# Transposes of normed tiles and of the projected u moved from TensorE to DMA in a decoder block on eight cores

## The chip, the cores and the metric

One Trainium2 chip, all 8 cores, the same program on each with its own two of the 16 sequences; the cores do not talk to each other. The metric is device time in microseconds (us) of the slowest core for one execution. Of TensorE's clock the traces give the granted share of full speed (1.00 is 2.4 GHz, 0.50 is 1.2 GHz).

## The reference, cut to what matters

Per token row of x (2048 tokens x 1024 per sequence):

```
h    = rmsnorm(x, norm_mix_g);  proj = h @ w_in          # q,k,v | u (512) | two gates (2 x 1024)
attn = softmax-merge of 3 dilated window groups (4 heads each, window/dilation = 128) @ w_attn_out
ssm  = GLU(gelu(S5 state-space scan of u) @ w_glu)
x    = x + (sigmoid(g0) * attn + sigmoid(g1) * ssm) @ w_out
h2   = rmsnorm(x, norm_ffn_g)
x    = x + (silu(h2 @ w_gate) * (h2 @ w_up)) @ w_down      # hidden width 2816
out  = rmsnorm(x, norm_final_g)
```

Matmuls contract over the partitions, so h and h2 (tokens on partitions after the norm) and u have to be transposed before they can be used.

## The kernel before, in words

All five engines run one hand-written program each (`pe_all`, `act_all`, `dve_all`, `pool_all`, `sp_all`), ordered by semaphores. In each the order is: attention of sequence 0 (`*_b`, q = 0), merge of sequence 0 (`*_d`), attention and merge of sequence 1, then the FFN (`*_ffn`) over both sequences in eight blocks of 512 tokens. An engine takes its instructions strictly in the written order, and a wait holds all that is behind it. SyncE (SP) issues nearly all loads and stores on one queue; POOL's queue carries the weights.

**h.** x comes in 32 tiles of 128 tokens (n = 0 to 31, 16 per sequence). For each: SP loads `xst` (`sp_a`), ACT squares and sums (`act_a`), DVE writes the normed bf16 tile `htm` (two buffers, `dve_a`, L524), TensorE transposes it in eight 128x128 pieces into PSUM bank 7 (`pe_a`, L534), and DVE copies the bank into its 128 columns of `H3`, the feature-major h of the current sequence (`dve_a_evac`, L540). For sequence 1 tiles 16 to 27 are made inside the merge of sequence 0, at the positions of `HOOKS` (load, norm) and `LATER` (transpose), as H3's columns come free: a merge block tb of 512 tokens reads H3 last in the gate matmuls counted by `d_g1`. Tiles 28 to 31 (`LATE`) are transposed in the first four iterations of the second attention.

**Attention.** `*_b` runs 48 iterations ix, one block of 128 queries each (16 per window group). PE makes scores, the transpose of q and k (L833), the transpose of the probabilities (L866), the projection of block ix + 3 (L813, L821) and pv of block ix - 1 (L885, L886). SP's iteration ix waits for block ix to be finished (which is engine iteration ix + 2), stores its state (L1258) and loads the state that block ix + 4 continues from (L1266). In the first sequence SP's iterations also carry the setup of the state-space matrices: stores (L461 to L468) and 16 small "Toeplitz" DMAs each time (`sp_mats_toeplitz`, L479), and two stores of a table `tang` that ACT makes (L374); after them the first loads of those matrices and tables (L768, L779).

**u.** `pe_c`, `act_c`, `dve_c` and `pool_c` are called twice per iteration with t = 2 ix and 2 ix + 1 and do what the tables say. `U_AT`: 16 projections of u (L617), copied by ACT into `Y`. `UT_AT`: eight transposes of eight 128x128 pieces each, Y to PSUM (L630), copied by DVE into `U` (L726). `GS_AT`: first use of U (L651), in the first sequence from ix = 30, in the second from ix = 26.

**Merge.** `*_d`: four blocks tb, in each eight steps dc of gate, attention and GLU matmuls (L1351 to L1381), with sigmoids on ACT (L1420 to L1424) and products on DVE, then the output projection of four tiles (L1396 to L1405), the residual add, and SP's store to `x1buf` (L1329).

**FFN.** Per block 22 steps of gate and up matmuls over `H2`, the feature-major h2 (L1651, L1658), then the down projection tile by tile (L1691, two halves of 22 matmuls per tile, three PSUM banks in turn). The next block's four tiles are loaded (`sp_f`), normed into `h2tm` (two buffers, `dve_f`, L1536), transposed on PE (`pe_f_tr`, L1543, bank 7) one ahead of each down tile, and copied by ACT into H2 (`act_f_evac`, L1549). The first block's four tiles are made inside the merge of sequence 1. SP loads the residual `xr` (L1558) and stores the result (L1570).

Of the kernel before, what the change touches and what calls it, by code (L numbers as in the profile page):

```python
# [20 lines left out]
NFC = DFF // 128  # L21
# [29 lines left out]
def build_program():  # L51
# [30 lines left out]
    with ExitStack() as top:  # L82
# [436 lines left out]
        def dve_a(e, n):  # L519
            p = n % 2  # L520
            e.wait_ge(sg["a_root"], n + 1)
            if n >= 2:
                e.wait_ge(sg["a_tr"], n - 1)
            e.scalar_tensor_tensor(out=htm[p][:], in0=xst[n % 4][:], scalar=rs[p][:, 0:1], in1=gain0[:], op0=ALU.mult, op1=ALU.mult).then_inc(sg["a_normed"], 1)  # L524

# [41 lines left out]
        UT_AT = [{2 * (20 + o): o for o in range(8)}, {44 + o: o for o in range(8)}]  # L567
# [34 lines left out]
        def t_bank(q, o):  # L602
            return bC[1] if q == 0 else bC[o % 2]


        def pe_c(e, q, t):
            if t in U_AT[q]:
                i = U_AT[q][t]
                if i == 0:
                    e.wait_ge(sg["wu_in"], 16 * (q + 1))  # L610
                    e.wait_ge(sg["a_evac"], 16 * (q + 1))
# [7 lines left out]
            if t in UT_AT[q]:  # L619
                o = UT_AT[q][t]  # L620
                if o == 0:
                    e.wait_ge(sg["c_u"], q * 16 + 16)
                if q == 0 and o >= 1:
                    e.wait_ge(sg["c_ucopy"], q * 8 + o)
                if q == 1 and o >= 2:
                    e.wait_ge(sg["c_ucopy"], q * 8 + o - 1)
                for gl in range(4):
                    for k in range(2):
                        o_ = (gl * 2 + k) * 128
                        ins = e.transpose(bfv(t_bank(q, o))[:, o_:o_ + 128], YF[:, o * 4 + gl, k, :], identb[:])  # L630
                ins.then_inc(sg["c_utr"], 1)
            if t in GS_AT[q]:
# [3 lines left out]
                if o == 0:  # L636
                    e.wait_ge(sg["c_ucopy"], q * 8 + 8)
# [47 lines left out]
        def act_c(e, q, t):  # L685
# [8 lines left out]
            if t in YO_AT[q]:  # L694
                o = YO_AT[q][t]
                if o == 0:
                    e.wait_ge(sg["c_utr"], q * 8 + 8)
# [12 lines left out]
        def dve_c(e, q, t):  # L710
# [12 lines left out]
            if t in UT_AT[q]:  # L723
                o = UT_AT[q][t]
                e.wait_ge(sg["c_utr"], q * 8 + o + 1)
                e.tensor_copy(out=U[:, o * 1024:(o + 1) * 1024], in_=bfv(t_bank(q, o))[:, :]).then_inc(sg["c_ucopy"], 1)  # L726
# [30 lines left out]


# [42 lines left out]
        def pe_b(e, q):  # L801
            N0 = q * NBLK

            def proj(ix):
# [3 lines left out]
                e.wait_ge(sg["a_evac"], 16 * q + min(ix + 1, 16))  # L808
# [100 lines left out]
            for ix in range(NBLK):  # L909
# [7 lines left out]
                if q == 1 and ix < 4:  # L917
                    pe_a(e, LATE + ix)
# [112 lines left out]
        def dve_b(e, q):  # L1031
# [81 lines left out]
            for ix in range(NBLK):  # L1113
# [10 lines left out]
                if q == 1 and ix < 4:  # L1124
                    dve_a_evac(e, LATE + ix)
                    if ix < 3:
                        dve_a(e, LATE + ix + 1)
# [114 lines left out]
        def sp_b(e, q):  # L1242
# [3 lines left out]
            if q == 0:  # L1246
                sp_a(e, 4)
                sp_a(e, 5)
                sp_setup_in2(e)
                for t in range(6, 11):  # L1250
                    sp_a(e, t)
            for ix in range(NBLK):
# [14 lines left out]
                if q == 0:  # L1267
                    if ix + 11 < 16:
                        sp_a(e, ix + 11)
                    sp_setup_out(e, ix)  # L1270
                if ix in C_FIRST[q]:
# [6 lines left out]
        def sp_setup_out(e, ix):  # L1278
# [4 lines left out]
            if ix in TOUT_AT:  # L1283
# [9 lines left out]
        LATER = [{pos: 15 + k for k, pos in enumerate(if_next) if k >= 1},  # L1293
                 {pos: k for k, pos in enumerate([(2, 3), (2, 5), (2, 7), (3, 1)])}]
# [12 lines left out]
        def sp_d(e, q):  # L1307
# [11 lines left out]
            for tb in range(4):  # L1319
                for dc in range(8):  # L1320
                    if (tb, dc) in HOOKS[q]:
                        front(e, HOOKS[q][(tb, dc)])
                for i in range(4):
                    tt = tb * 4 + i
                    n = q * 16 + tt
                    if q == 0 and tb == 3:
                        front(e, LATE + i)
# [7 lines left out]
        def pe_d(e, q):  # L1335
            later = pe_a if q == 0 else pe_f_tr
            for tb in range(4):
                tsl = slice(tb * 512, (tb + 1) * 512)
                for dc in range(8):
# [43 lines left out]
                    if (tb, dc) in LATER[q]:  # L1383
                        later(e, LATER[q][(tb, dc)])
                if tb == 0:
                    e.wait_ge(sg["wos_in"], 16 * (q + 1))
                for i in range(4):
# [20 lines left out]
                    if tb == 3 and (4, i) in LATER[q]:  # L1408
                        later(e, LATER[q][(4, i)])

        def act_d(e, q):
            front = act_a if q == 0 else act_f
            for tb in range(4):
                for dc in range(8):
# [12 lines left out]
                    if q == 1 and (tb, dc) in LATER[q]:  # L1427
                        act_f_evac(e, LATER[q][(tb, dc)])
# [4 lines left out]
        def dve_d(e, q):  # L1433
            front = dve_a if q == 0 else dve_f
            for tb in range(4):
                for dc in range(8):
# [15 lines left out]
                    if q == 0 and (tb, dc) in LATER[q]:  # L1452
                        dve_a_evac(e, LATER[q][(tb, dc)])
                for i in range(4):
# [7 lines left out]
                    if tb == 3 and (4, i) in HOOKS[q]:  # L1462
                        front(e, HOOKS[q][(4, i)])
                        dve_a_evac(e, LATER[q][(4, i)])
# [62 lines left out]
        def dve_f(e, n):  # L1527
# [10 lines left out]
        def pe_f_tr(e, n):  # L1538
            e.wait_ge(sg["f_normed"], n + 1)
            if n >= 1:  # L1540
                e.wait_ge(sg["f_evac"], n)
            for kc in range(8):
                ins = e.transpose(bfv(banks[7])[:, kc * 128:(kc + 1) * 128], h2tm[n % 2][:, kc * 128:(kc + 1) * 128], identb[:])  # L1543
            ins.then_inc(sg["f_tr"], 1)

        def act_f_evac(e, n):
            i = n % 4
            e.wait_ge(sg["f_tr"], n + 1)
            e.activation(out=H2[:, :, i * 128:(i + 1) * 128], in_=bfv(banks[7]).rearrange("p (k t) -> p k t", k=8), func=AF.Copy).then_inc(sg["f_evac"], 1)  # L1549

        def sp_ffn(e):
# [8 lines left out]
            for blk in range(NB):  # L1560
# [15 lines left out]
        def act_ffn(e):  # L1576
# [7 lines left out]
            for blk in range(NB):  # L1584
# [10 lines left out]
                for i in range(4):  # L1595
                    if more:
                        act_f_evac(e, nn + i)
                        if i + 2 < 4:
# [247 lines left out]
```

## Time and profile before

| | us |
|---|---|
| timed runs (3): median, lowest, highest | 2180.77, 2131.84, 2455.74 |
| the profiled execution | 2128.63 |
| its span (core 4, the slowest), other cores | 2127.1, 2113.8 to 2126.6 |
| granted TensorE clock, mean per core | 0.974 to 0.978 |

The span runs from the first to the last instruction of the slowest core; what lies around it is 1.5 us. The busy time of an engine is the time in which it executes; issuing a DMA, waiting and branching are not in it. Matmul records are pipelined and overlap, so the time a group costs is read from the start of the next one.

### The profile page before, as it was taken

Reading aid. Unit: us, or ns where it says so; the run is one execution under the profiler, and the core shown is the slowest. Engines: PE = TensorE matmul, PEld = TensorE weight load, DVE = VectorE, ACT = ScalarE, POOL = GpSimd, SP = SyncE. Lnnn points to the kernel's source line nnn. Section 1 sums busy time; section 2 is a strip of 40 time slices with the busy share of each in tenths; the row PEclk is TensorE's granted clock in tenths of the full one; section 3 lists DMA queues with packets and bytes.
Section 4 is the critical chain, followed back from the end, with each engine's and each line's share of the span. In section 5 each row is a group of like instructions: output and inputs, shape, how many; then the busy total and the mean of one; then the engine's idle time right before and its main releaser. Section 6 shows DMA issues by size and latency. Waiting matters only on the chain.

```text
span 2127.1 us, 37363 instructions; the slowest of 8 cores (2113.8 to 2127.1 us)
## 1 busy us (share of the span) xinstructions
PE 1963.3 (92%) x11880; PEld 1037.2 (49%) x11880; DVE 955.7 (45%) x1986; ACT 902.7 (42%) x1752; POOL 356.6 (17%) x645
## 2 busy tenths in 40 slices
PE   3888668699998999869999999999999999999998
PEld 2555446444444667644444444444444444444443
DVE  4984748545555548754454323232323232222312
ACT  3756538725445656872243132232324232323311
POOL 1655636300001235640000200000000000000000
PEclk9999879899999999989999999999999999999999
DMA  7525367662333333665234892020111112020201
GB/s 175 156 70 137 104 176 215 165 125 89 119 129 105 106 85 110 192 131 129 70 119 119 163 202 102 11 81 29 70 50 60 60 40 80 21 99 21 79 1 60
DMA packets 83068, 215.50 MB, mean 101 GB/s; under 512 B 15424, under 2 KB 39232, under 8 KB 78784
## 3 DMA queue, kind: packets, MB, share of 16 engines
q1 hardware_dynamic: 73600, 166.45, 23.4%
q0 software_dynamic: 9280, 46.66, 12.7%
q8 instruction: 103, 1.69, 0.3%
q14 instruction: 85, 0.70, 0.1%
HBM read 205.48 MB, written 57.39 MB: 124 GB/s over the span
## 4 chain that ended last, share of the span: by engine, by line
PE 76%; DVE 6%; issue 5%; DMA 5%; ACT 4%; SPq 2%; POOL 1%; DVEq 0%; ACTq 0%; POOLq 0%
PE bank L1658 14%; PE bank L1651 14%; PE bank L1691 14%; PE bank L1351 5%; PE bank L1356 5%; PE bank L813 4%; PE bank L1405 4%; PE bank L617 2%; PE bank L1381 2%; PE bank L1376 2%; PE bank L821 2%; DMA wg<-wqkv 1%; PE bank L1369 1%; SPq L479 1%; DMA xst<-x 1%
## 5 line engine op out<-in xcount | busy, mean ns | idle before, releaser
L1651 PE MATMUL bank<-h2fm,wgu 128*128 128x512 bf16 x1408 | 332.6, 379 | 0.0
L1658 PE MATMUL bank<-h2fm,wgu 128*128 128x512 bf16 x1408 | 332.6, 379 | 0.0
L1630 DVE TENSOR_TENSOR actb<-silu,bank 128x512 bf16<-128x512 f32 x176 | 121.0, 687 | 424.9 <-PE bank L1658 412.4
L1691 PE MATMUL bank<-wd,actb 128*128 128x512 bf16 x1342 | 294.2, 379 | 0.1
L1592 ACT ACTIVATE silu<-bank 128x512 f32<-128x512 f32 x176 | 105.1, 597 | 407.2 <-PE bank L1651 405.8
L1651 PEld LDWEIGHTS bank<-h2fm,wgu 128*128 128x128 bf16 x1408 | 137.8, 98 | 166.1
L1658 PEld LDWEIGHTS bank<-h2fm,wgu 128*128 128x128 bf16 x1408 | 137.7, 98 | 166.2
L813 PE MATMUL bank<-wg,h_fm 128*128 128x512 bf16 x768 | 192.9, 396 | 12.7 <-DMA wg<-wqkv 10.9
L1691 PEld LDWEIGHTS bank<-wd,actb 128*128 128x128 bf16 x1342 | 130.2, 98 | 152.1 <-issue 0.2
L967 ACT ACTIVATE prob<-bank,ob 128x256 bf16<-128x256 f32 (+1 forms) x384 | 136.5, 427 | 111.7 <-DVE ob L1059 86.9
L1517 ACT ACTIVATE junkf<-xr 128x1024 bf16<-128x1024 f32 x32 | 33.8, 1057 | 226.1 <-DVE xr L1610 226.1
L1351 PE MATMUL bank<-h_fm,dpw 128*128 128x512 bf16 x512 | 124.3, 387 | 3.8 <-ACT sA L1420 3.6
L813 PEld LDWEIGHTS bank<-wg,h_fm 128*128 128x128 bf16 x768 | 87.5, 122 | 78.4 <-issue 25.1
L1356 PE MATMUL bank<-h_fm,dpw 128*128 128x512 bf16 x512 | 122.1, 382 | 0.0
L821 PE MATMUL bank<-wg,h_fm 128*128 128x256 bf16 x768 | 102.6, 278 | 18.4 <-DVE qkT L1039 15.3
L821 PEld LDWEIGHTS bank<-wg,h_fm 128*128 128x128 bf16 x768 | 82.9, 120 | 47.1 <-issue 30.9
L1610 DVE TENSOR_TENSOR xr<-bank,xr 128x512 f32<-128x512 f32 x64 | 43.9, 689 | 137.3 <-PE bank L1691 128.8
L1059 DVE CUSTOM_DVE_ANT_0 bank<-bank,smask,st 128x128 f32<-128x128 f32 (+1 forms) x256 | 87.4, 402 | 19.7 <-PE bank L855 13.3
L1167 POOL TENSOR_TENSOR rp<-q,ropec 128x128 f32<-128x128 f32 x96 | 61.2, 637 | 206.4 <-ACT qktm L951 205.3
L1443 DVE TENSOR_TENSOR sE<-sE,bank 128x512 f32<-128x512 f32 x64 | 44.0, 687 | 93.4 <-ACT sE L1424 93.4
L1405 PE MATMUL bank<-wos,mrg 128*128 128x512 bf16 x384 | 84.2, 379 | 0.0
L1351 PEld LDWEIGHTS bank<-h_fm,dpw 128*128 128x128 bf16 x512 | 49.6, 99 | 64.7 <-issue 11.4
(197 smaller groups left out, 2847.9 us busy)
## 6 DMA issues: line engine op xcount, KB each, us to landing
xst<-x SPq DMA_DIRECT2D x32, 512.0 KB, 7.5
xres<-x SPq DMA_DIRECT2D x32, 512.0 KB, 5.4
x1buf<-xres SPq DMA_DIRECT2D x32, 512.0 KB, 3.6
xf<-x1buf SPq DMA_DIRECT2D x32, 512.0 KB, 4.1
xr<-x1buf SPq DMA_DIRECT2D x32, 512.0 KB, 3.3
out<-xr SPq DMA_DIRECT2D x32, 512.0 KB, 2.6
maty<-ssm_mats SPq DMA_DIRECT2D x16, 896.0 KB, 6.3
dpw<-wdp POOLq DMA_DIRECT2D x8, 1664.0 KB, 14.0
```

Of the source, the lines that this page charges most:

```text
L813: ins = e.matmul(bQK[:, :], lhsT=hblk[:, kc, :], rhs=W3[:, kc, 0:512], start=kc == 0, stop=kc == 7)
L821: ins = e.matmul(bV, lhsT=hblk[:, kc, :], rhs=W3[:, kc, 512:768], start=kc == 0, stop=kc == 7)
L967: ins = e.activation(out=prob[ix % 2][:, h * 256:(h + 1) * 256][:, cols], in_=bS2[par][:, (h // 2) * 256:(h // 2 + 1) * 256][:, cols], fun ...
L1059: ins = e.tensor_tensor_reduce(out=seen, in0=seen, in1=smask[:, lo:256], scale=-0.125, scalar=first, op0=ALU.add, op1=ALU.min, accum_out=o ...
L1351: ins = e.matmul(bG0[:, :], lhsT=W[:, kc, cs], rhs=H3[:, kc, tsl], start=kc == 0, stop=kc == 7)
L1356: ins = e.matmul(bG1[:, :], lhsT=W[:, 8 + kc, cs], rhs=H3[:, kc, tsl], start=kc == 0, stop=kc == 7)
L1405: ins = e.matmul(bO[2 * (i % 2) + half][:, :], lhsT=MG3[:, kc, i * 128:(i + 1) * 128], rhs=WO3[:, kc, half * 512:(half + 1) * 512], start= ...
L1592: e.activation(out=silu[m % 2][:], in_=banks[m % 2][:, :], func=AF.Silu).then_inc(sg["f_silu"], 1)
L1630: e.tensor_tensor(out=AC3[:, c, :], in0=silu[m % 2][:], in1=banks[2 + m % 2][:, :], op=ALU.mult).then_inc(sg["f_act"], 1)
L1651: ins = e.matmul(banks[m % 2][:, :], lhsT=W[:, kc, cs], rhs=H2[:, kc, :], start=kc == 0, stop=kc == 7)
L1658: ins = e.matmul(banks[2 + m % 2][:, :], lhsT=W[:, 8 + kc, cs], rhs=H2[:, kc, :], start=kc == 0, stop=kc == 7)
L1691: ins = e.matmul(bF[k % 3][:, :], lhsT=AC3[:, c, i * 128:(i + 1) * 128], rhs=WDF[c][:, half * 512:(half + 1) * 512], start=c == 0, stop=c ...
```

## The change

Three sets of transposes leave TensorE and become `dma_start_transpose` on SP's queue, 128 x 1024 bf16 each, from SBUF to SBUF: normed tiles 16 to 31 of h (`sp_a_turn`, straight into H3), all 32 normed tiles of h2 (`sp_f_turn`, into H2), and the 16 eighths of u (`sp_u_turn`, Y into U). With them go their PSUM copies on DVE and ACT. The transposes of tiles 0 to 15 stay on TensorE. A norm that reuses a buffer now waits for the DMA that read it to land (`aT0_in`, `aT1_in`, `fT0_in`, `fT1_in`), and PE waits for landed DMAs (`wait_h`, `uT_in`) where it waited for a copy. `UT_AT` is now keyed by SP's iteration. SP issues the turns of a merge block behind the x loads of that block and ahead of its x1 stores.

```diff
         def dve_a(e, n):
             p = n % 2
             e.wait_ge(sg["a_root"], n + 1)
-            if n >= 2:
+            if n >= 18:
+                e.wait_ge(sg[f"aT{p}_in"], 16 * ((n - 18) // 2 + 1))
+            elif n >= 2:
                 e.wait_ge(sg["a_tr"], n - 1)
...
+        def sp_a_turn(e, n):
+            e.wait_ge(sg["a_normed"], n + 1)
+            e.wait_ge(sg["d_g1"], 8 * ((n - 16) // 4 + 1))
+            tt = n % 16
+            e.dma_start_transpose(out=H3[:, :, tt * 128:(tt + 1) * 128], in_=htm[n % 2][:]).then_inc(sg[f"aT{n % 2}_in"], 16)
+
+        def wait_h(e, q, ix):
+            if q == 0:
+                e.wait_ge(sg["a_evac"], min(ix + 1, 16))
+            else:
+                for p in range(2):
+                    if min(ix, 15) >= p:
+                        e.wait_ge(sg[f"aT{p}_in"], 16 * ((min(ix, 15) - p) // 2 + 1))
...
-        UT_AT = [{2 * (20 + o): o for o in range(8)}, {44 + o: o for o in range(8)}]
+        UT_AT = [{19 + o: o for o in range(8)}, {21 + o // 2: 2 * (o // 2) for o in range(8)}]
...
                 if o == 0:
-                    e.wait_ge(sg["c_ucopy"], q * 8 + 8)
+                    e.wait_ge(sg["uT_in"], 16 * 8 * (q + 1))
...
+        def sp_u_turn(e, q, o):
+            if o == 0:
+                e.wait_ge(sg["c_u"], 16 * (q + 1))
+            e.dma_start_transpose(out=U[:, o * 1024:(o + 1) * 1024].rearrange("p (i m) -> p i m", i=8),
+                                  in_=Y[:, o * 1024:(o + 1) * 1024]).then_inc(sg["uT_in"], 16)
...
-                e.wait_ge(sg["a_evac"], 16 * q + min(ix + 1, 16))
+                wait_h(e, q, ix)
...
-                if q == 1 and ix < 4:
-                    pe_a(e, LATE + ix)
...
+            if q == 1:
+                for i in range(4):
+                    sp_a_turn(e, LATE + i)
             for ix in range(NBLK):
...
                     sp_setup_out(e, ix)
+                if ix in UT_AT[q]:
+                    sp_u_turn(e, q, UT_AT[q][ix])
+                    if q == 1:
+                        sp_u_turn(e, q, UT_AT[q][ix] + 1)
                 if ix in C_FIRST[q]:
...
                     if (tb, dc) in HOOKS[q]:
-                        front(e, HOOKS[q][(tb, dc)])
+                        k = HOOKS[q][(tb, dc)]
+                        front(e, k)
+                        if q == 1 and k >= 1:
+                            sp_f_turn(e, k - 1)
+                if q == 1 and tb == 2:
+                    sp_f_turn(e, 3)
+                if q == 0 and tb >= 1:
+                    for i in range(4):
+                        sp_a_turn(e, 12 + 4 * tb + i)
+                        if tb == 3:
+                            front(e, LATE + i)
                 for i in range(4):
...
-                    if q == 0 and tb == 3:
-                        front(e, LATE + i)
...
             if n >= 2:
-                e.wait_ge(sg["f_tr"], n - 1)
+                e.wait_ge(sg[f"fT{p}_in"], 16 * (n // 2))
...
+        def sp_f_turn(e, n):
+            i = n % 4
             e.wait_ge(sg["f_normed"], n + 1)
+            if n >= 4 and i == 0:
+                e.wait_ge(sg["f_up"], NFC * (n // 4))
+            e.dma_start_transpose(out=H2[:, :, i * 128:(i + 1) * 128], in_=h2tm[n % 2][:]).then_inc(sg[f"fT{n % 2}_in"], 16)
...
                         sp_f(e, 4 * (blk + 1) + i)
+                    sp_f_turn(e, 4 * (blk + 1))
+                    sp_f_turn(e, 4 * (blk + 1) + 1)
...
                     e.dma_start(out=out[rows_of(n), :], in_=xr[n % 2][:]).then_inc(sg[f"out{n % 2}_out"], 16)
+                    if more and i < 2:
+                        sp_f_turn(e, 4 * (blk + 1) + 2 + i)
                     if i + 2 < 4:
                         rr_load(n + 2)
...
-                e.wait_ge(sg["f_evac"], 4 * blk + 4)
+                for p in range(2):
+                    e.wait_ge(sg[f"fT{p}_in"], 16 * 2 * (blk + 1))
```

Left out of the diff are the removed functions `pe_f_tr` and `act_f_evac`, the removed calls of these, of `pe_a` and of `dve_a_evac` for the tiles named above, the removed u transposes on PE and their copies on DVE, and `act_c`'s wait before it overwrites Y, which goes from `c_utr` to `uT_in`.

## Rows read from the trace of the kernel before

**Rows 1.** The page: busy time, share of the span and instructions of the engines.

```profile
PE 1963.3 (92%) x11880; PEld 1037.2 (49%) x11880; DVE 955.7 (45%) x1986; ACT 902.7 (42%) x1752; POOL 356.6 (17%) x645
```

**Rows 2.** Stretches: us, then busy time of PE, PEld, DVE, ACT, POOL, clock, DMA.

```profile
415.00:665.00 250.00, 242.96 (x1182) 111.72 (x1183) 132.39 (x187) 109.44 (x174) 1.59 (x3) 0.98 0.42 118
...
666.00:820.00 154.00, 147.28 (x1383) 102.14 (x1381) 80.22 (x290) 90.50 (x245) 53.69 (x148) 0.99 0.31 86
...
955.00:1195.00 240.00, 238.74 (x1119) 107.94 (x1118) 114.95 (x167) 78.22 (x122) 5.89 (x11) 0.99 0.42 109
...
1200.00:2127.00 927.00, 919.89 (x4428) 423.59 (x4426) 250.07 (x360) 269.39 (x426) 12.15 (x23) 1.00 0.22 66
```

**Rows 3.** The chain that ended last, first sequence, 205 to 310 us.

```profile
216.65 0.55 PE bank L630 x8
...
232.26 0.85 PE bank L630 x8
...
239.87 0.55 PE bank L630 x8
...
261.35 0.32 SPq L374
...
303.76 3.66 DMA tab<-ssm_tab
```

**Rows 4.** Groups of instructions: busy us, mean ns, idle before; last row of tile h2tm.

```profile
L630 PE MATMUL bank<-identb,Y 128*128 128x128 bf16 x128 | 11.1, 237 | 0.0
...
L540 DVE COPY h_fm<-bank 128x1024 bf16<-128x1024 bf16 x32 | 21.8, 682 | 13.1 <-PE bank L534 13.1
...
L1549 ACT ACTIVATE h2fm<-bank 128x1024 bf16<-128x1024 bf16 x32 | 32.3, 1009 | 10.6 <-PE bank L1543 10.6
...
L1543 PE MATMUL bank<-identb,h2tm x224: 219/219/219, 1271.4 to 1996.3; 128*128 128x128 bf16 x112
```

**Rows 5.** TensorE in order of time, a down phase: start us, us, instruction.

```profile
1407.21 0.61 PE L1543 MATMUL bank<-identb,h2tm 128*128 128x128 bf16 x8
...
1407.66 9.66 PE L1691 MATMUL bank<-wd,actb 128*128 128x512 bf16 x44
```

**Rows 6.** TensorE in order of time, last block of the first merge.

```profile
655.51 0.61 PE L534 MATMUL bank<-identb,htm 128*128 128x128 bf16 x8 [2.05 <-DVE h_fm L540]
```

**Rows 7.** DMA issues of lines L479 and L1258: ns min/median/max; us to landing.

```profile
L479 SPq DMA_DIRECT2D ssm_mats<-kpad x128: 543/595/1476, 112.4 to 302.5; - x128
...
DMA to landing us min/median/max: 2.0/2.3/10.3
...
L1258 SPq DMA_DIRECT2D att<-ob x64: 319/320/875, 61.8 to 862.5; - x64
...
DMA to landing us min/median/max: 1.7/2.0/12.0
```

**Rows 8.** The page: a DMA queue, its packets, MB, share of 16 engines.

```profile
q1 hardware_dynamic: 73600, 166.45, 23.4%
```

**Rows 9.** In order of time, second attention: SyncE's queue, then TensorE.

```profile
805.67 0.32 SPq L1266 DMA_DIRECT2D st<-att  x1
...
819.97 0.32 SPq L1266 DMA_DIRECT2D st<-att  x1
...
822.24 1.06 PE L651 MATMUL bank<-U,matg 128*128 128x128 bf16 x16
```

**Rows 10.** SyncE's queue and DVE in order of time, the same down phase.

```profile
1404.36 0.32 SPq L1558 DMA_DIRECT2D xr<-x1buf  x1
...
1411.64 0.34 SPq L1570 DMA_DIRECT2D out<-xr  x1
...
1392.25 1.28 DVE L1536 SCALAR_TENSOR_TENSOR h2tm<-xf,frs,gain 128x1024 bf16<-128x1024 f32 x1 [0.17 <-DVE frs L1532]
...
1412.68 0.69 DVE L1610 TENSOR_TENSOR xr<-bank,xr 128x512 f32<-128x512 f32 x1 [1.11 <-PE bank L1691]
```

**Rows 11.** TensorE in order of time, first merge, a step dc.

```profile
497.52 1.89 PE L1351 MATMUL bank<-h_fm,dpw 128*128 128x512 bf16 x8 [1.40 <-ACT sA L1420]
```

More of the change, by code:

```diff
@@ L600, in u_bank @@
             return bC[1] if q == 0 else bC[i % 2]
-        def t_bank(q, o):
-            return bC[1] if q == 0 else bC[o % 2]
         def pe_c(e, q, t):
@@ L610, in pe_c @@
                     e.wait_ge(sg["wu_in"], 16 * (q + 1))
-                    e.wait_ge(sg["a_evac"], 16 * (q + 1))
+                    wait_h(e, q, 15)
                 if q == 0 and i >= 1:
@@ L618, in pe_c @@
                 ins.then_inc(sg["c_uproj"], 1)
[L619 to L631, printed above, removed]
             if t in GS_AT[q]:
@@ L696, in act_c @@
                 if o == 0:
-                    e.wait_ge(sg["c_utr"], q * 8 + 8)
+                    e.wait_ge(sg["uT_in"], 16 * 8 * (q + 1))
                 for i in range(2):
@@ L722, in dve_c @@
                 ins.then_inc(sg["c_scan"], 1)
[L723 to L726, printed above, removed]
             if t - 1 in GS_AT[q]:
@@ L1123, in dve_b @@
                 dve_c(e, q, 2 * ix)
[L1124 to L1127, printed above, removed]
+                if q == 1 and ix < 3:
+                    dve_a(e, LATE + ix + 1)
                 if q == 0:
@@ L1292, in build_program @@
                  {pos: k for k, pos in enumerate([(2, 1), (2, 3), (2, 5), (2, 7)])}]
-        LATER = [{pos: 15 + k for k, pos in enumerate(if_next) if k >= 1},
-                 {pos: k for k, pos in enumerate([(2, 3), (2, 5), (2, 7), (3, 1)])}]
         def pool_d(e, q):
@@ L1335, in pe_d @@
         def pe_d(e, q):
-            later = pe_a if q == 0 else pe_f_tr
             for tb in range(4):
@@ L1382, in pe_d @@
                     ins.then_inc(sg["d_zb"], 1)
-                    if (tb, dc) in LATER[q]:
-                        later(e, LATER[q][(tb, dc)])
                 if tb == 0:
@@ L1407, in pe_d @@
                             ins.then_inc(sg["d_o"], 1)
-                    if tb == 3 and (4, i) in LATER[q]:
-                        later(e, LATER[q][(4, i)])
         def act_d(e, q):
@@ L1426, in act_d @@
                         front(e, HOOKS[q][(tb, dc)])
-                    if q == 1 and (tb, dc) in LATER[q]:
-                        act_f_evac(e, LATER[q][(tb, dc)])
             if q == 0:
@@ L1451, in dve_d @@
                         front(e, HOOKS[q][(tb, dc)])
-                    if q == 0 and (tb, dc) in LATER[q]:
-                        dve_a_evac(e, LATER[q][(tb, dc)])
                 for i in range(4):
@@ L1463, in dve_d @@
                         front(e, HOOKS[q][(4, i)])
-                        dve_a_evac(e, LATER[q][(4, i)])
         NB = NF4 // 4
@@ L1534, in dve_f @@
             if n >= 2:
-                e.wait_ge(sg["f_tr"], n - 1)
+                e.wait_ge(sg[f"fT{p}_in"], 16 * (n // 2))
             e.scalar_tensor_tensor(out=h2tm[p][:], in0=xf[p][:], scalar=frs[p][:, 0:1], in1=gain1[:], op0=ALU.mult, op1=ALU.mult).then_inc(sg["f_normed"], 1)
-        def pe_f_tr(e, n):
+        def sp_f_turn(e, n):
+            i = n % 4
             e.wait_ge(sg["f_normed"], n + 1)
[L1540 to L1549, printed above, removed]
+            if n >= 4 and i == 0:
+                e.wait_ge(sg["f_up"], NFC * (n // 4))
+            e.dma_start_transpose(out=H2[:, :, i * 128:(i + 1) * 128], in_=h2tm[n % 2][:]).then_inc(sg[f"fT{n % 2}_in"], 16)
         def sp_ffn(e):
@@ L1595, in act_ffn @@
                 for i in range(4):
-                    if more:
-                        act_f_evac(e, nn + i)
-                        if i + 2 < 4:
-                            act_f(e, nn + i + 2)
+                    if more and i + 2 < 4:
+                        act_f(e, nn + i + 2)
                     norm_back(4 * blk + i)
@@ L1660, in pe_ffn @@
                 if blk == 0:
-                    pe_f_tr(e, 4)
                     for c in range(NFC):
@@ L1678, in pe_ffn @@
                     n = 4 * blk + i
-                    if more and n >= 1:
-                        pe_f_tr(e, 4 * (blk + 1) + i)
                     for half in range(2):
```

## The prediction, on record before the change was run

> **What bounds the kernel now.** I read the page's busy times first, then the stretches, then the chain of work that ended last, then the removed instructions as groups and in TensorE's own order of time, and last SyncE's queue with its issue and landing times.
>
> TensorE (PE) is busy 92% of the span [rows 1], but not evenly. By stretches [rows 2]: in the FFN (1200 to 2127 us) it works 919.9 of 927 us at the full granted clock, and in the merge stage of either sequence (415 to 665, 955 to 1195 us) 243 of 250 and 238.7 of 240. There a PE instruction less is time less. In the second sequence's attention it is 147.3 of 154 us up to the point where u is transposed (820 us). The first sequence's attention is another matter: the chain of waits goes through PE, ACT and POOL until about 261 us, and from 261.35 (SP stores the table `tang`) to 303.76 (the first table load) it lies on SyncE's queue, one issue behind the other [rows 3]. That stretch is set by how fast SP issues.
>
> **What the change takes off PE.** A normed tile or an eighth of u costs eight 128x128 transposes. Their records are 219 ns (h2) to 237 ns (u) long, but they are pipelined [rows 4]; what one group takes from PE's order is seen where the next one starts: 1407.21 to 1407.66, so 0.445 us [rows 5].
>
> - FFN: 28 tiles (x224 records [rows 4]), 28 x 0.445 = 12.5 us. PE has no hole here, so all of it counts if H2 is filled in time.
> - Merge of sequence 1: the tiles 0 to 3 of the FFN, 4 x 0.445 = 1.8 us.
> - Merge of sequence 0: tiles 16 to 27, 12 x 0.445 = 5.3 us, and the wait before tile 27, whose bank the copy on DVE had not yet emptied: 2.05 us [rows 6]. Together 7.4. The copy goes too, so nothing stands behind that wait; the next matmuls write other banks.
> - Start of the second attention: tiles 28 to 31, 4 x 0.445 = 1.8 us.
> - u of sequence 1: 8 x 0.445 = 3.6 us, in iterations where PE is the bound.
> - u of sequence 0: eight groups, but the chain holds three, 0.55 + 0.85 + 0.55 = 2.0 us [rows 3]. The others lie beside ACT, POOL or SP.
>
> Sum 29.1 us. DVE loses 16 copies into H3 and 16 into U of 0.68 us each, ACT 32 of 1.01 us [rows 4]; in the stretches of [rows 2] neither engine is busy above 53%, so I cost this at nothing. Were they the bound, it would be a gain, not a loss.
>
> **What it adds.** 16 tiles of h, 32 of h2 and 16 eighths of u make 64 transposing DMAs of 128x1024 bf16 (256 KB each), all on SP's queue. The trace has no such DMA, so two prices are open.
>
> Issue time on SP, x. Below: 0.32 us, a plain store of 128 rows [rows 7]. Above: the Toeplitz DMA of 64 pieces takes 0.595 [rows 7]; a tile cut into 256-byte pieces has 1024 of them, and if time went by pieces that is 16 x 0.595 = 9.5 us. The medians of the two kinds are 0.32 and 0.595 for 132 and 16 to 32 KB, so bytes don't set them and the near end is the likelier; I take twice the Toeplitz row, x = 1.2.
>
> Time to landing, y. Below: 2.0 us, the store of attention state. Above: 73600 packets took 23.4% of 16 engines' span [rows 8], 0.108 us each; 1024 packets over 16 engines are 6.9 us, on the 2.0 of a small DMA 8.9. The nearest rows (2.0 and 2.3 us [rows 7]) speak for the low part; I take y = 4.
>
> Now each place. *u of sequence 0*: the turns stand in SP's iterations 19 to 26. The first four fall before 261.35, where SP waits for ACT's `tang` and has some 10 us to spare. The last four stand in the SP-bound stretch: 4 x 1.2 = 4.8 us, in full. Everything behind them (state loads, the Toeplitz and table DMAs) moves by as much, and DVE and PE wait for these. *u of sequence 1*: two turns in each of the iterations 21 to 24, behind that iteration's state load. The first pair can go at 806.0, the last pair at 820.3 [rows 9]; landing at 820.3 + 2 x 1.2 + 4 = 826.7. PE's first use of U starts at 822.24 [rows 9] and now waits for it: 4.5 us, with the scores and pv of all later blocks behind it on PE. *Tiles 28 to 31*: SP stands in front of the first attention store until tile 31 is normed; that store's buffer is wanted two iterations later, so nothing, and so are DVE's new waits for a landed turn two tiles back (11 us apart in the merge). *Merges*: the turns come behind the x loads and ahead of the x1 stores, which wait for the output projection anyway; nothing. *FFN*: DVE's third and fourth norm wait for the first two turns; these go at f_up's end, about 1387.4, and land by 1393.8, against a norm at 1392.25, while PE has three banks of 4.75 us each before it needs one back, 1402: hidden. Between out store and xr load SP issues a turn; the load moves by 1.2 us and DVE's use of it at 1412.68 is 5 us behind its landing (issue at 1404.36, 3.3 us). The last turn goes at 1412.0 and lands by 1417.2 (out store at 1411.64 [rows 10]), against the next block at about 1426: 8 us of cover, and 1 us per block and us beyond it, seven times. State loads behind turns in the ring: 1.0 us in all. New costs 4.8 + 4.5 + 1.0 = 10.3.
>
> **The sum.** 29.1 - 10.3 = 18.8 us off. The profiled execution took 2128.6 us (span 2127.1, 1.5 around it): 2109.8, say 2110. The three timed runs have a median of 2180.8, 52 us above the profiled execution, and their lowest is 2131.8; I forecast an execution like the profiled one.
>
> A rule that speaks against the change: the Trainium skill, *VectorE: DVE Perf Modes*, section "The three transpose paths", gives 1309 ns for a 128x128 bf16 transpose by DMA against 390 for TensorE's, and the rules of that page prefer TensorE where PSUM is a fit destination. Its 390 is not what this trace shows (0.056 us of PE per transpose in a row of eight). No run here shows a DMA transpose yet; if its 1309 held eight times per tile, one after the other, a tile would take an estimated 10.5 us, beyond the bound of the rows, and the time would lie near 2213 us.
>
> **Rivals.** *A. The turn is slow in SP's queue* (the other side). One mechanism: each turn holds the queue for s us, on SP or in the ring behind it. Place: the four in the first sequence's SP-bound stretch and the eight of u in the second, which start at 806.0 and are needed at 822.24. Cost 4s + (8s + 4 - 16.2) = 12s - 12.2, against 29.1 of gain; it decides from s = 3.4 us. With s = 5: 47.8, so 2128.6 - 29.1 + 47.8 = 2147. For it: no row shows this instruction, 5 lies inside the row bounds (0.32 to 9.5), and eight column blocks are eight patterns. Against: the longest of 128 Toeplitz issues is 1.48 us [rows 7]. At the upper bound, 9.5, it would be 2128.6 - 29.1 + 101.8 = 2201.
>
> *B. All is hidden*: x near 0.4 and y near 2, the u wait vanishes (820.3 + 0.8 + 2 = 823.1, 0.9 us) and the SP stretch pays 1.6. 2128.6 - 29.1 + 2.5 = 2102. For it: the queue's own rows. Against: a new price at its lowest bound on both counts.
>
> *C. The change doesn't relieve PE outside the FFN*: in the merges and attention another engine takes over each freed slot (ACT's sigmoids, held up by an x load). Then 12.5 + 1.8 stay, against 10.3 of cost: 2125. For it: PE waits for ACT's `sA` there, once for 1.40 us [rows 11] and once for 1.57. Against: PE stands at 97 to 99% there.
>
> **How the numbers follow.** Forecast 0.45; A 0.29 (of which 0.17 ends over 2% slower, s above some 7, and 0.12 between); B 0.17; C 0.09. What a measurement of this kernel can tell from no change is about 2%, 43 us. The full 29.1 us is 1.4%, so faster by over 2% needs what no step holds: 0.03, inside B's share, for gains I don't see. Slower by over 2% is A's far part, 0.17. Within 2%: 0.80. Range: low end 2097, B and some 5 us; high end 2165, A with s = 6.5.
>
> **What would show it.** PE's L1543 and L630 gone and L534 down to 128 records; in a down phase the L1691 groups following at 9.50 instead of 9.94 us; in the FFN no PE idle before L1651. The turn's rows on SP: about 1.2 us each with 4 to landing; over 3.4 the forecast is wrong in sign. The wait of PE for the first use of U in sequence 1: 4.5 us. The stretch from the `tang` store to the first table load: 42.4 us now, 47 then. If blocks of the FFN begin with a wait on a turn, the cover of 8 us was wrong.

## The result, and the profile after

Two of the six executions of each kernel fell in a slower state of the chip, in which the cores of one die show a lower clock, and are left out of all ratios. The other four of the changed kernel have a median of 2122.7 us, those of the kernel before, run beside them, 2132.0. The ratio is 0.9958, 95% interval 0.9941 to 0.9974: 8.9 us less (5.5 to 12.6). That is inside 2%, in the direction and the range of the forecast, and less than half of the 18.8 us forecast.

The page of the profiled execution, beside [rows 1] and [rows 8]; its slowest core is core 5, before it was core 4, so rows in order of time below are of core 4 in both:

```profile
span 2121.1 us, 36294 instructions; the slowest of 8 cores (2104.3 to 2121.1 us)
...
PE 1941.2 (92%) x11368; PEld 1010.3 (48%) x11368; DVE 937.0 (44%) x1954; ACT 872.6 (41%) x1720; POOL 353.8 (17%) x645
...
q1 hardware_dynamic: 141184, 183.23, 28.7%
```

TensorE has 512 instructions less (64 groups of eight), DVE and ACT 32 copies less each, and SyncE's queue carries 67,584 packets more: 1056 for each of the 64 turns.

The turns themselves, with the tiles h, h2 (both of core 5) and U; after the line, issue in ns min/median/max:

```profile
L533 SPq DMA_TRANSPOSE h_fm<-htm x16: 1217/1218/1667, 505.1 to 693.3; - x16
...
DMA to landing us min/median/max: 2.8/2.8/9.3
```

```profile
L1547 SPq DMA_TRANSPOSE h2fm<-h2tm x32: 1216/1343/5443, 1099.8 to 1985.7; - x32
...
DMA to landing us min/median/max: 2.8/3.6/9.7
```

```profile
L760 SPq DMA_TRANSPOSE U<-Y x16: 1215/1283/2932, 229.8 to 824.4; - x16
...
DMA to landing us min/median/max: 2.8/3.3/7.9
```

So x is 1.2 to 1.3 us where I took 1.2, and y is 2.8 to 3.6 where I took 4. These prices were good. The sum was not, so the places have to be read one by one. I cut the span of each core at the first or last start of the same lines (u projection, first use of U, gate matmuls, output projection, first FFN matmul) and took the mean over the eight cores. The third column is the profiled pair; the last takes, in each stretch, the mean over all profiled executions of this study with the same code there (3 to 10 of them), less the same mean for the old code. Where a stretch of the attention has no edit of its own, the kernels are grouped by how the u of its sequence is turned.

| stretch | forecast | after less before | same code, means |
|---|---|---|---|
| start to the first u projection (no edit) | 0 | +2.3 | +1.0 |
| last u projection to first use of U, sequence 0 | +4.8 - 2.0 = +2.8 | +4.6 | 86.9 - 83.0 = +3.9 |
| from there to the first merge | 0 | +0.5 | +0.4 |
| first merge | -7.4 | -4.6 | 242.0 - 246.4 = -4.4 |
| start of attention 2 to last u projection | -1.8 | +1.2 | 129.8 - 130.7 = -0.9 |
| from there to first use of U, sequence 1 | -3.6 + 4.5 = +0.9 | +0.4 | 27.1 - 26.6 = +0.5 |
| from there to the second merge | +1.0 | +1.1 | +0.8 |
| second merge | -1.8 | -1.3 | 238.4 - 240.6 = -2.2 |
| FFN to the end | -12.5 | -12.1 | 919.7 - 931.7 = -12.0 |
| sum | -18.8 | -7.9 | -12.9 |

The FFN gave what was forecast. What is missing sits in three places: the first merge, the start of the second attention, and the first sequence's SP-bound stretch.

**FFN.** A down phase of four tiles begins at 1385.02 and the next block's matmuls at 1423.00: 37.98 us, 9.50 per tile, as forecast, against 9.94 with the transposes. DVE waits for a landed turn, as in the last row here (on core 5 for 13.5 us in seven waits), while PE never does:

```profile
1385.02 38.15 PE L1689 MATMUL bank<-wd,actb 128*128 128x512 bf16 x176
...
1423.00 1.89 PE L1652 MATMUL bank<-h2fm,wgu 128*128 128x512 bf16 x8
```

```profile
1388.08 1.28 DVE L1539 SCALAR_TENSOR_TENSOR h2tm<-xf,frs,gain 128x1024 bf16<-128x1024 f32 x1 [0.86 <-DMA h2fm<-h2tm]
```

The stretches of core 4 beside [rows 2] say the same of the FFN (second row): PE busy 906.41 us where it was 919.89, and idle 7.6 of 914 us. The first row is the first merge, and comes below.

```profile
415.00:665.00 250.00, 241.83 (x1108) 107.38 (x1109) 127.93 (x181) 112.62 (x181) 3.35 (x7) 0.97 0.53 135
...
1200.00:2114.00 914.00, 906.41 (x4199) 410.61 (x4197) 250.26 (x359) 243.18 (x398) 8.79 (x17) 1.00 0.27 74
```

**The SP-bound stretch.** SyncE's queue on core 4, beside the first and last of [rows 3]:

```profile
260.69 0.32 SPq L374 DMA_DIRECT2D ssm_tab<-tang  x1
...
261.54 2.94 SPq L760 DMA_TRANSPOSE U<-Y  x1
...
271.60 1.26 SPq L760 DMA_TRANSPOSE U<-Y  x1
...
285.63 1.32 SPq L760 DMA_TRANSPOSE U<-Y  x1
...
294.02 1.27 SPq L760 DMA_TRANSPOSE U<-Y  x1
...
308.73 0.87 SPq L783 DMA_DIRECT2D tab<-ssm_tab  x2
```

Four turns, as forecast, but the first stands directly behind two stores of 1 MB each and holds the queue for 2.94 us (2.9 on all eight cores). The four take 6.8 us here and 7.6 in the mean of the eight cores, where 4.8 was costed. From the `tang` store to the first table load the eight cores need 47.4 us in the mean, against 41.0 before. On core 4 it is 48.0, from issue to issue, where it was 41.9; the forecast had 47 for 42.4, which counts to the load's own start. Ahead of the store the forecast held: from the last u projection to it there are 50.3 us, before 52.5, so taking the three groups of transposes out of the chain gave 2.2 us, for a forecast of 2.0. PE's first use of U now also waits for the last turn, 0.7 to 2.3 us over the cores:

```profile
298.27 1.86 PE L653 MATMUL bank<-U,matg 128*128 128x128 bf16 x16 [2.20 <-DMA U<-Y]
```

**The first merge.** The wait of 2.05 us before tile 27 [rows 6] is gone with its tile. The waits of PE there are now these (us in total, times, longest):

```profile
PE bank L1363 <- ACT sA L1428: 1.7, 9, 0.2
...
PE bank L1409 <- DVE mrg L1455: 0.8, 4, 0.2
```

Nine times, and in a fixed pattern: in each of the last three blocks, ahead of the fourth, sixth and eighth gate step, each time after a step in which ACT has also normed a tile. In order of time:

```profile
615.75 1.89 PE L1363 MATMUL bank<-h_fm,dpw 128*128 128x512 bf16 x8
...
621.71 1.89 PE L1363 MATMUL bank<-h_fm,dpw 128*128 128x512 bf16 x8 [0.19 <-ACT sA L1428]
...
627.32 1.89 PE L1363 MATMUL bank<-h_fm,dpw 128*128 128x512 bf16 x8
```

A step that waits lasts 621.71 - 615.75 = 5.96 us, one that doesn't 627.32 - 621.71 = 5.61. The wait is written as 0.19, but it costs 0.35: the idle time is counted from the end of the last matmul, and matmuls that follow without a gap overlap by 0.16. ACT's row of work in the next such step:

```profile
627.58 0.60 ACT L1432 ACTIVATE sE<-bank 128x512 f32<-128x512 f32 x1 [1.56 <-PE bank L1393]
628.08 1.05 ACT L510 ACTIVATE junk<-xst 128x1024 bf16<-128x1024 f32 x1
629.02 0.19 ACT L510 ACTIVATION_READ_ACCUMULATOR junk<-xst 128x1 f32 x1
629.35 1.28 ACT L515 ACT_TABLE_LOAD   x1
630.64 0.29 ACT L515 ACTIVATE ss<-ss,cst 128x1 f32<-128x1 f32 x1
631.03 0.20 ACT L517 ACTIVATE rs<-ss 128x1 f32<-128x1 f32 x1
631.25 1.28 ACT L1428 ACT_TABLE_LOAD   x1
632.54 0.60 ACT L1428 ACTIVATE sA<-bank 128x512 f32<-128x512 f32 x1
```

From `sE` to the next `sA` ACT waits for nothing: square, table load, two short activations, table load back, sigmoid. `sA` ends at 633.14 and frees a bank that PE, done with the step before, wants at 632.9. Before, the eight transposes (0.445 us) stood on PE within this span, between two gate steps, and gave ACT the time. ACT's share of the whole merge, 112.6 of 250 us in the stretches above, shows nothing of this. The trace of the kernel before did show it, on core 1, in the one such step that had no transposes ahead of it: 486.86 - 480.90 = 5.96 us, with the same small wait.

```profile
480.90 1.89 PE L1351 MATMUL bank<-h_fm,dpw 128*128 128x512 bf16 x8
486.86 1.89 PE L1351 MATMUL bank<-h_fm,dpw 128*128 128x512 bf16 x8 [0.18 <-ACT sA L1420]
```

In the mean of the eight cores, the part behind the last gate step (two tiles and the wait, forecast 2.9 us) got 3.6 us shorter. The part ahead of it, with the other ten tiles (forecast 4.5), gave 1.0.

**The start of the second attention.** PE's first u projection needs `wus`, which POOL fetches in iteration 3. Before, and after:

```profile
706.57 1.92 PE L617 MATMUL bank<-wus,h_fm 128*128 128x512 bf16 x8 [0.94 <-DMA wus<-wu]
```

```profile
706.06 1.92 PE L632 MATMUL bank<-wus,h_fm 128*128 128x512 bf16 x8 [2.55 <-DMA wus<-wu]
```

Here the wait grew by 1.6 us, about the 1.8 us of transposes taken out ahead of it. But this pair overstates it, since in the kernel before the load happened to land early, 7.7 us after its issue on core 4 where it took 9.2 in the changed kernel. Over the executions with the same code PE gets to the first u projection 1.5 us earlier than before (37.9 us from the end of the merge for 39.4) and waits 0.5 us longer for `wus` (2.4 for 1.9).

### The profile page after: what moved, and what is told of

The parts are those of the page before. It is cut to its first block, busy times and chain, and to the rows that moved or that the text cites. A ratio compares the mean times of both kernels' runs of the same rounds, so it can differ in the third digit from the quotient of the medians.

```text
span 2121.1 us, 36294 instructions; the slowest of 8 cores (2104.3 to 2121.1 us)
## 1 busy us (share of the span) xinstructions
PE 1941.2 (92%) x11368; PEld 1010.3 (48%) x11368; DVE 937.0 (44%) x1954; ACT 872.6 (41%) x1720; POOL 353.8 (17%) x645
## 3 DMA queue, kind: packets, MB, share of 16 engines
q1 hardware_dynamic: 141184, 183.23, 28.7%
## 4 chain that ended last, share of the span: by engine, by line
PE 73%; DVE 6%; ACT 6%; DMA 5%; issue 5%; SPq 3%; POOL 1%; DVEq 0%; ACTq 0%; POOLq 0%
PE bank L1652 14%; PE bank L1659 14%; PE bank L1689 14%; PE bank L1363 5%; PE bank L1368 4%; PE bank L1415 4%; PE bank L817 4%; PE bank L632 2%; PE bank L1393 2%; PE bank L1388 2%; PE bank L825 2%; DMA wg<-wqkv 1%; PE bank L1381 1%; PE bank L870 1%; SPq L479 1%
## 5 line engine op out<-in xcount | busy, mean ns | idle before, releaser
L1061 DVE CUSTOM_DVE_ANT_0 bank<-bank,smask,st 128x128 f32<-128x128 f32 (+1 forms) x256 | 87.6, 403 | 27.1 <-PE bank L859 15.1
```

What stands on the lines that cost most here:

```text
L1061: ins = e.tensor_tensor_reduce(out=seen, in0=seen, in1=smask[:, lo:256], scale=-0.125, scalar=first, op0=ALU.add, op1=ALU.min, accum_out=o ...
```

## The experiments

All ratios are to the kernel before, timed beside each set (1 to 4, 5 to 8, 9 to 11); the changed kernel itself was not timed again beside the later ones. The stretches are the means over eight cores of one profiled execution.

**1 to 4: the parts alone, and one load moved.** `e1_ffn_only` turns only h2 by DMA; the h and u parts of the diff are undone. In short:

```diff
-            if q == 1:
-                for i in range(4):
-                    sp_a_turn(e, LATE + i)
...
-                if ix in UT_AT[q]:
-                    sp_u_turn(e, q, UT_AT[q][ix])
-                    if q == 1:
-                        sp_u_turn(e, q, UT_AT[q][ix] + 1)
```

> Only the 32 normed tiles of the FFN are turned by DMA; tiles 16 to 31 of h and u stay on TensorE as before. Theory S (the gain is lost at single places, not in the FFN): the FFN gives 12.1 us and the second merge 1.3, so 13 us less than before, ratio about 0.994, which is more than the whole change gave (9 us). Rival C (contention: 64 turns of many small packets slow other transfers everywhere, each part falls short in the same proportion): half of the 64 turns, so about half of 9 us, ratio 0.998.

Measured: 0.9949 (0.9931 to 0.9966). The FFN stretch is 919.7 and the second merge 238.3, both as in the changed kernel; the first merge has its old 245.9. The h2 part is worth what it was forecast to be worth, and that alone is as much as the whole change. Rival C, contention everywhere, asked for 0.998.

`e2_h_and_ffn` undoes only the u part.

> The change without its u part: u is transposed on TensorE as before. Theory S: the u part alone costs 4 to 6 us (turn issues in the stretch of the first sequence that SyncE's queue sets, and the wait for U in the second), so 15 us less than before, ratio 0.993, with the first merge 4 to 5 us shorter and the start of the second attention not shorter, as it ends at the load of wus. Rival C: between half and the whole of 9 us, ratio 0.996 to 0.997.

Measured: 0.9933 (0.9904 to 0.9962). First merge 241.8: the same 4.4 us as with u's turns, so u's turns have no part in what is missing there. The u stretch of sequence 0 is back at 82.8 us.

`e3_u_only` has u's turns, and h and h2 on TensorE.

> Only u is turned by DMA, in both sequences; h and h2 stay on TensorE. Theory S: slower than before by 4 to 6 us, ratio 1.002 to 1.003: the stretch from the tang store to the first table load 48 to 49 us instead of 42.4, and a wait of 3 us for U in the second sequence against 3.6 us of transposes saved. Rival C: a quarter of the turns, a quarter of the gain, ratio 0.999.

Measured: 1.0025 (1.0009 to 1.0041): slower than before. The u stretch of sequence 0 is 86.9, as in the changed kernel. The cost belongs to the places of u's turns and not to the number of transfers, which here is a quarter.

`e4_wus_early` is the changed kernel with POOL's second `wus` load one iteration earlier:

```diff
-                if q == 1 and ix == 3:
+                if q == 1 and ix == 2:
```

> The changed kernel with POOL's second load of wus one iteration earlier (iteration 2 instead of 3), nothing else. Theory S: in the changed kernel TensorE reaches the first u projection of the second sequence before this load has landed (wait 2.5 to 3.5 us, 0.9 to 1.6 in the kernel before), which hides what the four removed transposes gave; loaded some 4 us earlier the wait goes and the kernel gets 2 to 3 us shorter than the change, ratio to before about 0.9945. Rival C: no difference from the change, 0.9958.

Measured: 0.9948 (0.9931 to 0.9965). On core 4 POOL issues the load at 690.26 where it was 696.40, and PE starts without a wait:

```profile
701.42 1.92 PE L632 MATMUL bank<-wus,h_fm 128*128 128x512 bf16 x8
```

The stretch is 127.8 us against 130.4. The ratios don't part this kernel from the changed one; the stretch does.

**5 to 8: the moves together and one by one.** `e5_no_u_wus_early` is e2 with the `wus` load moved.

> The change without its u part and with the load of wus one iteration earlier. Theory S: 0.9933 of the run without u, less 2.7 us for the wait for wus: 0.992 of the kernel before, the fastest so far, and the time to the first u projection about 131.5 us in the mean of the cores. Rival (the two changes overlap, or POOL is held up by the earlier load): 0.993.

Measured: 0.9892 (0.9869 to 0.9914), 2110.8 us: 23 us less than before, and more than the 0.992 expected. The stretch in which the load stands is 2.0 us shorter than in e2, which is a quarter of the step between the two ratios; the rest of that step is not explained.

`e6_u0_early` sends the turns of sequence 0 two at a time in iterations 19 to 22, ahead of the SP-bound stretch:

```diff
-        UT_AT = [{19 + o: o for o in range(8)}, ...
+        UT_AT = [{19 + o // 2: 2 * (o // 2) for o in range(8)}, ...
```

> The changed kernel with the eight turns of u of the first sequence two at a time in SyncE's iterations 19 to 22, so that all are issued before the tang store. Theory Q (the turns cost what they add to SyncE's own order of issues behind the tang store): the stretch from the last u projection to the first use of U gets 3 to 5 us shorter (87.2 to about 83.5 in the mean of the cores), ratio to before 0.9940. Rival P (they cost through the DMA ring and through PE's and DVE's lost order, wherever they stand): the stretch stays within 1 us of 87.2 and the ratio at 0.9958.

Measured: 0.9922 (0.9899 to 0.9944). The stretch falls from 87.2 to 83.0, where it was with the transposes on PE. SyncE's queue of core 4 shows where the turns went: 11 us of issues before the `tang` store, nearly all in time for which SP had waited for ACT.

```profile
224.47 2.69 SPq L760 DMA_TRANSPOSE U<-Y  x2
...
253.23 2.66 SPq L760 DMA_TRANSPOSE U<-Y  x2
...
257.26 0.38 SPq L374 DMA_DIRECT2D ssm_tab<-tang  x1
...
299.34 0.86 SPq L783 DMA_DIRECT2D tab<-ssm_tab  x2
```

Store to load is 42.1 us on core 4, where it was 41.9 before the change. The stretch is back at its old length and not 2.0 us below it: the store comes 51.3 us after the last u projection in the mean (50.3 in the changed kernel, 52.5 before), and store to load takes 42.1 for the old 41.0. So even well placed, these eight turns only draw level with the transposes.

`e7_u1_early` starts the pairs of sequence 1 one iteration sooner, 20 to 23:

```diff
-..., {21 + o // 2: 2 * (o // 2) for o in range(8)}]
+..., {20 + o // 2: 2 * (o // 2) for o in range(8)}]
```

> The changed kernel with the turns of u of the second sequence in SyncE's iterations 20 to 23 instead of 21 to 24. Theory L (the wait of 2.6 to 3.7 us for U is the landing of the last pair, nothing else): one iteration of 4.1 to 4.8 us earlier it is gone, ratio to before 0.9945. Rival (SyncE's queue is full there, each pair takes 2.6 us of an iteration, and state loads come late instead): no gain, 0.9958, with waits for st.

Measured: 0.9913 (0.9892 to 0.9934). The wait for U, in the changed kernel

```profile
822.17 1.05 PE L653 MATMUL bank<-U,matg 128*128 128x128 bf16 x16 [3.12 <-DMA U<-Y]
```

and 2.6 to 3.7 us over the cores, is gone:

```profile
817.91 1.06 PE L653 MATMUL bank<-U,matg 128*128 128x128 bf16 x16
```

The stretch falls from 27.0 to 23.8. Against the 26.6 of the transposes that is 2.8 us less, where 3.6 was forecast for them. The ratio is lower than the 0.9945 expected, by more than these 3.2 us.

`e8_all_early` has the three moves at once.

> The changed kernel with all three moves: wus one iteration earlier, the turns of u of the first sequence in iterations 19 to 22, those of the second in 20 to 23. Theory: the gains add, 2.7 + 4 + 3 us off the changed kernel, ratio to before about 0.9915, level with the version that leaves u on TensorE. Rival: u on DMA stays a loss and this is slower than 0.992.

Measured: 0.9910 (0.9888 to 0.9932), stretches 83.9, 128.6 and 23.8. Each of the three places keeps most of its own gain, and yet the kernel is only level with e7: the ratios are too wide to add such terms. It is also not shown to be level with e5 (0.9892), which leaves u on TensorE.

**9 to 11: u of one sequence by DMA, ACT's share, and the load in the old kernel.** `e9_u1_only_dma` has h and h2 by DMA, u by DMA only in sequence 1 (iterations 20 to 23), and the `wus` load early:

```diff
-        UT_AT = [{19 + o: o for o in range(8)}, ...
+        UT_AT = [{2 * (20 + o): o for o in range(8)}, {}]
+        SPU_AT = {20 + o // 2: 2 * (o // 2) for o in range(8)}
```

> h and h2 by DMA, u by DMA only in the second sequence (iterations 20 to 23), u of the first sequence on TensorE, wus one iteration earlier. Theory: the second sequence's u is worth its 2.8 us on DMA once it lands in time, the first sequence's is not, because that stretch is set by SyncE's queue: 2.8 us below the version with all u on TensorE, ratio to before about 0.988, the fastest. Rival: with SyncE's turns the attention loses it again, ratio 0.989 to 0.990.

Measured: 0.9901 (0.9886 to 0.9916), 2110.8 us. That is the rival's number and not the 0.988 of the theory: level with e5 and ahead of both kernels. The stretch before the first use of U did get shorter (24.3 us for 26.6 in e5), but the whole kernel does not show it.

`e10_short_square` is the changed kernel with ACT's square over 64 of 1024 columns, for the tiles from 16 on:

```diff
-            e.activation(out=junk[:], in_=xst[n % 4][:], func=AF.Square, ...
+            w = 64 if n >= 16 else D
+            e.activation(out=junk[:, 0:w], in_=xst[n % 4][:, 0:w], func=AF.Square, ...
```

> The changed kernel, but ACT's sum of squares for tiles 16 to 31 runs over 64 of the 1024 columns (the norm of the second sequence is then not the reference's), which takes about 0.9 us off ACT per norm. Theory A (in the merge of the first sequence ACT's norm, two table loads and three sigmoids now outlast a TensorE step, and TensorE waits some 0.2 us for sA nine times): these waits go, the first merge gets 1.5 to 2 us shorter (241.6 to about 240), nothing else moves. Rival (TensorE waits for something else that is put down to ACT): the merge stays at 241.6.

Measured: 0.9924 (0.9906 to 0.9942). The square takes 0.25 us for 1.05:

```profile
623.07 0.25 ACT L511 ACTIVATE junk<-xst 128x64 bf16<-128x64 f32 x1
```

On core 4 no wait for `sA` is left and every gate step behind the first lasts 5.61 us, while DVE's four waits of 0.2 us (`mrg`) stay. The first merge takes 237.6 us, where the changed kernel takes 241.6 and all kernels with the full square 242.0 in the mean. That is 4.0 to 4.4 less, more than the 1.5 to 2 expected. It can be read off. On core 4 nine steps at 0.35 are 3.2, and the first step is 0.4 shorter. Over the eight cores the gate steps of the last three blocks last 3.7 us more than 5.61 each in the changed kernel and 0.3 us more in this one, and the first step gives 0.6. So ACT was the bound of these nine steps.

`e11_before_wus_early` is the kernel before with the `wus` load moved, the one-line edit of e4.

> The kernel before with the load of wus one iteration earlier, nothing else. Theory M (the load hid the removed transposes): here TensorE waits only 0.9 to 1.6 us for wus, so at most 1.3 us are won, ratio 0.9994, less than half of what the same move gave the changed kernel (2.7 us). Rival: the same 2.7 us, so the move has nothing to do with the change.

Measured: 0.9995 (0.9982 to 1.0007), which leaves room for a gain of 3.8 us. The stretches don't bear theory M out. The three profiled executions with the old code wait for `wus` 1.3, 2.1 and 2.5 us in the mean of the cores, so the 0.9 to 1.6 belongs to one execution. Against them the earlier load makes the stretch 2.6 us shorter (128.1 for 130.7); in the changed kernel and its kin it makes it 2.2 shorter (127.6 for 129.8). The load is worth about the same in either kernel, and that it hid the removed transposes is not shown.

## Why the prediction was right in direction and wrong in size

**Right.** *The FFN term*: 12.5 forecast, 12.0 to 12.1 measured, 0.43 us per tile. Eight transposes cost PE about 0.445 us and not eight records of 0.219. *The second merge*: 1.8 and 1.3 to 2.2. *The copies at nothing*: true in the FFN, where PE is still busy 99% of the time. *The cover of 8 us in the FFN*: no block begins with a wait for a turn. *x and y* in the median: 1.22 to 1.34 and 2.8 to 3.6 us, for 1.2 and 4. *The three groups in the chain of sequence 0*: 2.0 forecast, 2.2 measured ahead of the `tang` store. Rival A needed s = 3.4 us; the one turn that came near it (2.94) was one of four in its place. The rule against the change, the Trainium skill's *VectorE: DVE Perf Modes*, "The three transpose paths", had a part of the truth. Its 1309 ns for one 128x128 block is measured by no run here; read as eight times in a row it gave an estimated 10.5 us a tile, and there the trace differs: all eight blocks are issued in 1.22 us and have landed 2.8 us after the issue at best. That TensorE is to be preferred does not hold for h2 (12 us gained), and it does for u where the change puts its turns (e2, e3). Rival B asked for the queue's own prices and had a part of the truth only in y.

**Wrong, in this order of size.**

1. *"The copy goes too, so nothing stands behind that wait; the next matmuls write other banks."* The first merge gave 4.4 to 4.6 of the 7.4 us. The wait itself went, and its two tiles with it; the ten tiles ahead of them gave 1.0 us of 4.5. I looked at the bank of tile 27 and not at the engine that runs a gate step beside PE. ACT's row of a step with a norm was just under PE's step with the transposes, and outlasts the step without them: 9 x 0.35 = 3.2 us given back, against 2.8 to 3.0 missing. e10 shows it: with the square cut short the nine waits are gone and the merge is 4.0 us shorter. The step that failed is "There a PE instruction less is time less", and behind it the reading that an engine busy for less than 53% of a stretch bounds no step of it. This is rival C's mechanism, which I had at 0.09 with the right engine ("ACT's sigmoids, held up by an x load"), but as a whole or nothing. The wait of 1.40 us in [rows 11] was indeed an x load (ACT waited 1.10 us for `xst` in that step), but that a load 1.10 us late costs PE 1.40 says that ACT has no slack in such a step. I never summed ACT's instructions of one step against 5.61.
2. *"Start of the second attention: tiles 28 to 31, 4 x 0.445 = 1.8 us."* Of these 0.9 came in the mean over executions, and none in the profiled pair (+1.2). PE does get to the first u projection 1.5 us earlier. Behind the four groups stands the `wus` load, for which PE already waited 0.94 us on core 4, and 0.5 us goes into a longer wait for it. I costed the stretch by PE's busy share of 147.3 in 154 us, and didn't ask which wait stood between the transposes and its end. That this wait is the whole cause is not shown: with the load moved up in both kernels, the stretch is 128.1 us with the transposes (e11) and 127.6 without, so a part of the 1.8 stays away even then. Executions with the same code differ by up to 2.5 us here, so the cause stays open in part.
3. *"4 x 1.2 = 4.8 us, in full."* The mechanism was right, and e6 shows it: with the turns ahead of the stretch the 3.9 us are gone. Its size was 6.4 us from store to load in the profiled pair and 5.7 in the means over executions, as the four issues took 7.6 us and not 4.8. The turn right behind the two big stores takes 2.9 us on every core; why, no run shows. The net of +2.8 for sequence 0 was +3.9.
4. *"Wait for U: 4.5 us."* It was 2.6 to 3.7. The net of the stretch, +0.5 for +0.9, looks good partly by luck. The sum set a landing at 826.7 against a first use at 822.24, and took off 3.6 us for the transposes ahead of that use as well; with both, the wait would have been 8.1 us. In the trace the last pair goes at 817.65 and not at 820.3, because SP's iterations move up with PE's, and it lands at 3 us and not 4. The transposes gave 2.8 us and not 3.6. e7 takes the wait away.

The first three come to 3.0 + 0.9 + 1.1 = 5.0 of the 5.9 between -18.8 and the stage means' -12.9; a further +1.0 is in the first stretch, in which the change touches nothing. That stretch is 130.5 to 133.6 us over thirteen profiled executions and 127 to 138 over cores, so I can't say whether it is an effect or chance. The first merge is half of what is missing. The timed ratio says -8.9 with an end of its interval at -12.6; the 4 us between it and the stage means stay open as well. The profiled pair has -7.9 in the mean over cores and -6.0 in its slowest core, but its execution of the kernel before was a short one: 2120.7 us in the mean over cores, where later executions of that kernel have 2123 to 2124, against 2113.1 of the changed kernel.

Taken part by part: h2 by DMA carries the gain, h adds 3.4 us by the ratios (e1, e2) and 5.3 by its two stretches, and u by DMA where the change puts it costs 5 (e3 against the kernel before, 1.0025; e2 against the changed kernel, 0.9933 for 0.9958, whose intervals overlap). A kernel without u's turns and with the `wus` load earlier (e5) is 1.1% faster than before, two and a half times what the change gives.

## What to carry to other kernels

When an engine at 97% gets shorter steps, sum the instructions of the next busiest engine over one step before the gain is written down: what counts is not its share over the stretch but its longest step. Work removed ahead of a wait is worth only what that wait leaves, so look for the next load behind it. Check such a reading on the old kernel too: here the same move of the load gave both kernels about the same. One profiled execution is not enough to size a stretch whose repeats differ by 2 us. A DMA that replaces work on a full engine belongs where the issuing queue waits for others; the same eight turns cost 4 us or nothing against TensorE's transposes by where they stood.

## What the runs showed of the hardware

- In this kernel a transposing DMA of 128x1024 bf16 within SBUF takes 1.22 us of SyncE's time to issue and lands 2.8 us later at best, 2.8 to 3.6 in the median, up to 9.7. It makes 1056 packets, 256 KB in pieces of about 256 bytes. q1's share of the sixteen engines rose from 23.4 to 28.7% for 67,584 packets: 0.053 x 16 x 2121 us / 67584 = 27 ns each (an estimate from these shares), a quarter of the 108 ns of the mean packet before [rows 8].
- The issue of such a DMA right behind two stores of 1 MB took 2.9 us on all eight cores, and single ones of h2 took up to 5.4; the medians stay at 1.2 to 1.3.
- A PE wait written as 0.19 us costs 0.35 us of its order (steps of 5.96 and 5.61 us), since the records of 128x512 matmuls that run without a gap overlap by 0.16 at their ends.
- ACT's two table loads take 1.28 us each, 2.56 of the 5.6 us of ACT's row in a gate step with a norm.
